# Softmax attention outputs computed feature-major, with the inverse denominators turned and repeated

**Trace summary.** How to read it: one execution, slowest core, us unless ns; L and a number is a source line. 1 busy time by engine, 2 the same in 40 slices (tenths; PEclk the granted TensorE clock), 3 DMA queues, 4 the chain that set the end, 5 groups by cost and what they waited for, 6 DMA issues and landing times.

```text
span 1534.6 us, 26579 instructions
## 1 busy us (share of the span) xinstructions
PE 1519.6 (99%) x10450; PEld 1444.0 (94%) x10450; DVE 934.6 (61%) x1606; ACT 603.2 (39%) x1098; POOL 402.8 (26%) x437
## 2 busy tenths in 40 slices
PE   9999999999999999999999999999999999999998
PEld 6899878999999999999988998799999999999997
DVE  3323676579893279973422347657889723899523
ACT  4322167236452135542222313752454511455412
POOL 3280020444331003222305400305342210122222
PEclk9999999999999999999999999999999999999998
DMA  5321254223243223312233212632333332332222
GB/s 207 122 71 57 84 202 162 67 78 141 106 144 100 72 83 138 111 58 85 79 98 125 76 56 94 234 106 75 110 110 134 115 104 74 106 142 83 63 75 87
DMA packets 44456, 162.54 MB, mean 106 GB/s; under 512 B 5792, under 2 KB 8256, under 8 KB 43264
## 3 DMA queue, kind: packets, MB, share of 16 engines
q1 hardware_dynamic: 39680, 129.70, 25.6%
q0 software_dynamic: 2464, 28.26, 4.8%
q10 hardware_dynamic: 2208, 3.15, 0.6%
HBM read 149.08 MB, written 30.88 MB: 117 GB/s over the span
## 4 chain that ended last, share of the span: by engine, by line
PE 91%; DVE 5%; issue 1%; DMA 1%; ACT 1%; POOL 0%; POOLq 0%; SPq 0%; DVEq 0%
PE PSUM L2327 31%; PE PSUM L1964 30%; PE PSUM L2014 14%; PE PSUM L2039 8%; PE PSUM L1940 5%; DVE XN L1675 1%; PE PSUM L2192 1%; DVE RS L1259 1%; PE PSUM L2254 1%; PE PSUM L2187 1%; PE PSUM L2030 1%; DMA CAV<-ca_v 0%; DMA CAK<-ca_kt 0%; DVE XNL L1635 0%; DVE WL L1254 0%
## 5 line engine op out<-in xcount | busy, mean ns | idle before, releaser
L1254 DVE TENSOR_TENSOR WL<-RAW,WH 128x1024 fp32r<-128x1024 f32 (+2 forms) x140 | 174.1, 1245 | 339.1 <-ACT WH L879 339.1
L879 ACT ACTIVATE WH<-RAW 128x1024 fp32r<-128x1024 f32 (+2 forms) x140 | 129.4, 926 | 481.0 <-PE PSUM L1964 313.4
L2327 PE MATMUL PSUM<-XNH,WH 128*128 128x320 f32 x544 | 168.7, 310 | 0.5 <-DVE WL L1670 0.5
L2327 PE MATMUL PSUM<-XNL,WH 128*128 128x320 f32 x544 | 167.7, 308 | 0.0
L2327 PE MATMUL PSUM<-XNH,WL 128*128 128x320 f32 x544 | 167.6, 308 | 0.0
L1964 PE MATMUL PSUM<-XNH,WH 128*128 128x320 f32 x560 | 128.8, 311 | 1.0 <-DVE XNL L1635 1.0
L1964 PE MATMUL PSUM<-XNL,WH 128*128 128x320 f32 x560 | 127.2, 308 | 0.0
L1964 PE MATMUL PSUM<-XNH,WL 128*128 128x320 f32 x560 | 127.2, 308 | 0.0
L830 POOL COPY TAIL<-GP 128x2 f32 x44 | 25.8, 587 | 383.8 <-DVE GP L1769 340.5
L1964 PE MATMUL PSUM<-YH,WH 128*128 128x320 f32 x544 | 123.7, 308 | 0.0
L1964 PE MATMUL PSUM<-YH,WL 128*128 128x320 f32 x544 | 123.6, 308 | 0.0
(11 more groups left out here) (298 smaller groups left out, 3807.1 us busy)
## 6 DMA issues: line engine op xcount, KB each, us to landing
RAW<-w_gu SPq DMA_DIRECT2D x88, 512.0 KB, 3.9
RAW<-w_in SPq DMA_DIRECT2D x40, 512.0 KB, 3.6
RAW<-w_down SPq DMA_DIRECT2D x32, 384.0 KB, 3.0
RAW<-w_down SPq DMA_DIRECT2D x32, 320.0 KB, 2.9
CAK<-ca_kt SPq DMA_DIRECT2D x16, 512.0 KB, 4.9
CAV<-ca_v SPq DMA_DIRECT2D x16, 512.0 KB, 4.9
RAW<-w_out SPq DMA_DIRECT2D x16, 512.0 KB, 3.6
ca_kt_copy<-ca_kt POOLq DMA_DIRECT2D x16, 512.0 KB, 5.5
```

Source lines behind the costliest of these rows:

```text
L879: nc.scalar.activation(WH[:, s, 0:width], RAW[:, s, 0:width], ACT.Copy).then_inc(hi_ready[s], 1)
L1254: nc.vector.tensor_tensor(WL[:, s, 0:width], RAW[:, s, 0:width], WH[:, s, 0:width].bitcast(F32), ALU.subtract).then_inc(lo_ready[s], 1)
L2327: last = nc.tensor.matmul(out, w[:, P * k:P * (k + 1)], x, start=start and k == 0 and p == 0, stop=stop and k == KT // 2 - 1 and p == 2)
```

**Timings so far.**

- time, median of 3 runs: 1535.18 us (1533.92 to 1537.48)
- profiled execution: own time / span: 1536.24 us / 1534.6 us
- TensorE (PE) busy, share of the span: 1519.6 us, 99%
- VectorE (DVE) busy: 934.6 us, 61%
- ScalarE (ACT) busy: 603.2 us, 39%
- GpSimd (POOL) busy: 402.8 us, 26%
- chain that ended last, by engine: PE 91%, DVE 5%, issue 1%, DMA 1%, ACT 1%

**Task.**

```python
def sink_attention(q, k, v, valid, sinks):
    ...
    p = jnp.exp(s - m)
    denom = jnp.sum(p, axis=-1, keepdims=True) + jnp.exp(sk - m)
    return jnp.einsum('bnkgqt,bntkd->bnqkgd', (p / denom).astype(v.dtype), v)

def bias_attention(q, k, v, valid, bias):
    ...
    p = jax.nn.softmax(s, axis=-1)
    return jnp.einsum('bnhqt,bnthd->bnqhd', p.astype(v.dtype), v)

    mixed = jnp.concatenate([oa, ob, oc], axis=-1)   # retention 384, window 384, chunk-band 256
    hp = hp + mp @ w_out[l]
```

**Change tried.**

- The window and chunk-band outputs are computed with features on partitions: the values are the weights (64 columns a head) and the turned probabilities move (384 columns for a key/value head's three query heads, 128 for a chunk-band head). The two heads of a pair write different partitions of one bank.
- The inverse denominators are written by a reciprocal whose input is repeated 64 times along a head (384 or 256 elements a partition, into SP, three buffers), turned by TensorE (3 or 2 transposes a unit), copied out of PSUM by ScalarE, and multiplied by VectorE with the outputs.
- Before the last unit's output TensorE turns the retention tiles alone (15 transposes a layer). High and low parts of the other tiles are formed from SBUF, in five parts.
- The projection's first matmuls wait for the retention tiles (k = 0), the window tiles (k = 3) and the chunk-band tiles (k = 6) in turn; it uses banks 4 to 7 instead of 0 to 3.

```diff
+            for u in ATT_UNITS[n + 1:n + 2]:
+                for k in repeat_jobs(u):
+                    job(k, "act")
+            if n == len(ATT_UNITS) - 1:
+                for b in range(BLOCKS):
+                    job(("mix", b), "dve")
...
-        MIX_JOBS = [(b, a) for a in range(2) for b in range(BLOCKS if a == 0 else SAMPLE)]
+        MIXED_PARTS = [("swa", 0), ("swa", 1), ("sample", 0), ("ca", 0), ("ca", 1)]
+        REPEATED = [u for u in ATT_UNITS if repeat_jobs(u)]
...
+        def repeated(u):
+            return SP[:, REPEATED.index(u) % 3, :, :]
+        def inverse_columns(u, n):
+            return heads(repeated(u)[:, 0:n // 2, :])
...
# ScalarE
+            def take_repeat(l, u):
+                for k in repeat_jobs(u):
+                    n = G_SWA if u[0] == "swa" else H_CA // 2
+                    att_done.wait(act, l, k)
+                    out_act.done(nc.scalar.activation(repeated(u)[:, 0:n, :], bank(k, P * n)
+                                                      .rearrange("p (s n) -> p s n", s=n), ACT.Copy), k)
...
+                    take_repeat(l, u)
...
-                for b, a in MIX_JOBS:
-                    att_done.wait(act, l, ("mix", b, a))
...
+                for b in range(BLOCKS):
+                    att_done.wait(act, l, ("mix", b))
...
+                for part in MIXED_PARTS:
+                    if part[0] != "sample":
+                        out_dve.wait(act, l, out_jobs((part[0], 1 if part[0] == "ca" else 0))[0])
+                    mixed_hi.done(nc.scalar.activation(mixed_part(XNH, part), mixed_source(part), ACT.Copy), part)
# VectorE, finish_probs
-                    inverse.done(nc.vector.reciprocal(small(u, "inv", 6), small(u, "den", 6)), u)
+                    inverse.done(nc.vector.reciprocal(inverse_columns(u, 6), spread(small(u, "den", 6), [P, 6, HEAD_DIM])), u)
...
-                    inverse.done(nc.vector.reciprocal(small(u, "inv", 4), small(u, "sum", 4)), u)
+                    inverse.done(nc.vector.reciprocal(inverse_columns(u, 4), spread(small(u, "sum", 4), [P, 4, HEAD_DIM])), u)
# VectorE, take_out
-                        inverse.wait(dve, l, u)
+                        out_act.wait(dve, l, repeat_jobs(u)[0])
                         take(l, k, nc.vector.tensor_tensor(
-                            heads(T[:, i, slot:slot + n // 2, :]), bank(k, n * 64).rearrange("p (h d) -> p h d", h=n),
-                            spread(small(u, "inv", n), [P, n, HEAD_DIM]), ALU.mult))
+                            T[:, i, slot:slot + n // 2, :], bank(k, n * 64).rearrange("p (s n) -> p s n", n=P),
+                            repeated(u)[:, 0:n // 2, :], ALU.mult))
# TensorE
+            def repeats(l, u):
+                for key in repeat_jobs(u):
+                    free_bank(l, key)
+                    inverse.wait(pe, l, u)
+                    for s in range(G_SWA if u[0] == "swa" else H_CA // 2):
+                        last = nc.tensor.transpose(bank(key)[:, P * s:P * (s + 1)], repeated(u)[:, s, :], IDENT)
+                    att_done.done(last, key)
...
-                        for g in range(G_SWA):
+                        for kb in range(first, 2):
                             for kv in range(KV_SWA):
-                                out = bank(key)[:, 64 * (2 * g + kv):64 * (2 * g + kv + 1)]
-                                for kb in range(first, 2):
-                                    c = 512 * g + 256 * kv + P * kb
-                                    last = mm(out, PTS[:, c:c + P], T[:, i - 1 + kb, SWA_V, 64 * kv:64 * kv + 64],
-                                              start=kb == first, stop=kb == 1)
+                                rows = slice(64 * kv, 64 * kv + 64)
+                                probs = PTS[:, :].rearrange("p (g n) -> p g n", g=G_SWA)[:, :, 256 * kv + P * kb:][:, :, 0:P]
+                                last = mm(bank(key, G_SWA * P)[rows].rearrange("p (g n) -> p g n", g=G_SWA),
+                                          T[:, i - 1 + kb, SWA_V, rows], probs, start=kb == first, stop=kb == 1)
                     elif kind == "ca":
-                        for h in range(H_CA):
+                        for pair in range(H_CA // 2):
                             for kb in range(i + 1):
-                                c = P * ((i + 1) * h + kb)
-                                last = mm(bank(key)[:, 64 * h:64 * h + 64], ca_turned(i)[:, c:c + P],
-                                          T[:, kb, CA_V + h // 2, 64 * (h % 2):64 * (h % 2) + 64],
-                                          start=kb == 0, stop=kb == i)
+                                for a2 in range(2):
+                                    rows = slice(64 * a2, 64 * a2 + 64)
+                                    c = P * ((i + 1) * (2 * pair + a2) + kb)
+                                    last = mm(bank(key)[rows, P * pair:P * pair + P], T[:, kb, CA_V + pair, rows],
+                                              ca_turned(i)[:, c:c + P], start=kb == 0, stop=kb == i)
...
+            def turn_retention(l):
+                ret_gated.wait(pe, l, "gated")
+                for b in range(BLOCKS):
+                    key = ("mix", b)
+                    free_bank(l, key)
+                    for c in range(3):
+                        last = nc.tensor.transpose(bank(key)[:, P * c:P * c + P], T[:, b, ret_slots(b).start + c, :], IDENT)
+                    att_done.done(last, key)
...
+                    for v in ATT_UNITS[n + 1:n + 2]:
+                        repeats(l, v)
+                    if n == len(ATT_UNITS) - 1:
+                        turn_retention(l)
                     outs(l, u)
```

More of the change, by code:

```diff
@@ L61 @@
 LOWEST = -3.0e38
+OUT_BANK = 4
 TOKEN_SLOTS = 15
@@ L324, in out_jobs, with repeat_jobs @@
             return [({"swa": "swa out", "ca": "ca out", "ca sample": "cas out"}[kind], i)]
+        def repeat_jobs(unit):
+            return [("repeat", *unit)] if unit[0] in ("swa", "ca") else []
         ATT_UNITS = [("ca sample", 0), ("ca", 0), ("ca sample", 1), ("swa", 1), ("ca sample", 2), ("swa", 2), ("ca sample", 3),
@@ L348, in build @@
                 job(("cas back",), "dve")
-        MIX_JOBS = [(b, a) for a in range(2) for b in range(BLOCKS if a == 0 else SAMPLE)]
-        for b, a in MIX_JOBS:
-            job(("mix", b, a), "dve")
+        MIXED_PARTS = [("swa", 0), ("swa", 1), ("sample", 0), ("ca", 0), ("ca", 1)]
+        REPEATED = [u for u in ATT_UNITS if repeat_jobs(u)]
         order = {k: n for n, k in enumerate(jobs)}
-        FIRST_BANK = -len(jobs) % 8
+        FIRST_BANK = (OUT_BANK - len(jobs)) % 8
         att_done = signal("att_done", jobs)
@@ L357, in build @@
         out_act = signal("out_act", [k for k in jobs if taker[k] == "act"])
-        mixed_hi = signal("mixed_hi", ["sample"] + MIX_JOBS)
-        mixed_sample_lo = signal("mixed_sample_lo", ["sample"])
+        mixed_hi = signal("mixed_hi", list(range(BLOCKS)) + MIXED_PARTS)
+        mixed_lo = signal("mixed_lo", MIXED_PARTS)
         RET_STEPS = [[("scores", 0)]]
@@ L599, in small, with mixed_part, mixed_source @@
             return SM[0:rows, ATT_UNITS.index(u) % 4, ("shift", "sum", "sink", "den", "inv").index(what), 0:n]
+        def repeated(u):
+            return SP[:, REPEATED.index(u) % 3, :, :]
+        def inverse_columns(u, n):
+            return heads(repeated(u)[:, 0:n // 2, :])
+        def mixed_part(x, part):
+            kind, pair = part
+            if kind == "sample":
+                return mixed_cols(x, SAMPLE, 3, 5)
+            first, n = (3, G_SWA) if kind == "swa" else (3 + G_SWA, H_CA // 2)
+            start = block_start(2 * pair)
+            return x[:, first:first + n, start:start + 2 * P].rearrange("p s (b n) -> p s b n", b=2)
+        def mixed_source(part):
+            kind, pair = part
+            if kind == "sample":
+                return MS[:, :, :]
+            first, n = (SWA_OUT, G_SWA) if kind == "swa" else (CA_OUT, H_CA // 2)
+            return T[:, 2 * pair:2 * pair + 2, first:first + n, :].rearrange("p b s n -> p s b n")
         def spread(ap, shape):
@@ L1050, in _ @@
                             hi(l, OUT_UNIT + m)
[L1051 to L1054, removed]
-                    att_done.wait(act, l, ("mix", b, a))
[L1056 to L1059, removed]
+                for b in range(BLOCKS):
+                    att_done.wait(act, l, ("mix", b))
+                    src = bank(("mix", b), 3 * P).rearrange("p (t n) -> p t n", t=3)
+                    mixed_hi.done(nc.scalar.activation(mixed_cols(XNH, b, 0, 3), src, ACT.Copy), b)
+                att_done.wait(act, l, out_jobs(ATT_UNITS[-1])[-1])
+                for part in MIXED_PARTS:
+                    if part[0] != "sample":
+                        out_dve.wait(act, l, out_jobs((part[0], 1 if part[0] == "ca" else 0))[0])
+                    mixed_hi.done(nc.scalar.activation(mixed_part(XNH, part), mixed_source(part), ACT.Copy), part)
```

(26 more changed lines are left out.)

**Forecast.** TensorE was taken as the bound, with VectorE and ScalarE feeding it with little time to spare. Some 10 us saved against 12 us late gave +2 us a layer, +4 us in all: 1539 us, range 1525 to 1548.

**Outcome.** New time over old: 1.004, so close to no change.

| | before | after |
|---|---|---|
| time, median | 1535.04 us (7 runs) | 1541.19 us (7 runs, 1539.02 to 1541.98) |
| ratio to before | | 1.004, 95% interval 1.003 to 1.005: slower by 0.4% |
| profiled span | 1534.6 us | 1539.3 us |

A forecast was written before the change was run, and what follows sets the result against it.

The forecast's parts named there:

- Outputs with values as weights: Window and chunk-band outputs on TensorE: 1.6 us a window unit, about 0.3 us per two chunk-band matmuls; saves 4.5 plus 3.5 us.
- 20 transposes added, 20 taken away: TensorE's transposes: repeating the inverses adds 20, the end of the layer loses 20, so no net cost.
- The hand-over: From the last window output's end to the projection's first product: shortened from 7.05 to about 5 us.
- VectorE's inverses: Reciprocals over 384 or 256 elements on VectorE: about 2.5 and 1.7 us instead of 0.2, 15 us more a layer.
- The first inverse: Directly ahead of VectorE's copy of F, for which TensorE already waits 0.51 us: +1.5 us.
- The second inverse: On VectorE, delays window scores whose exponentials were read as arriving just in time: +1.5 us.
- All inverses together: VectorE's wide reciprocals make TensorE 12 us late: 1.5, 1.5 and 9 us, after idle time absorbs some 2.5 us.
- +2 us a layer: Net over each layer: 12 us late against 10 us saved, so +4 us in all.
- saving and lateness: The two sides of the sum per layer: some 10 us shed by TensorE, 12 us late through VectorE's inverses.

**Why the prediction held in direction and nearly in size, and where its terms were off.**

The forecast was 1539 us, slower, and the time is 1541.19 us. The main cause is the one forecast. The inverse denominators are written 64 times along a head by the reciprocals themselves, and these, over 384 and 256 elements, take 2553 and 1751 ns against 192 and 177 ns for 6 and 4. That puts 15.7 us a layer on VectorE, and TensorE waits for it. With the reciprocals kept short and their results copied 64 times instead (360 and 294 ns), and nothing else altered, the changed kernel took 1527.4 us: 13.8 us less, and 0.5% below the kernel before (0.9951, 0.9935 to 0.9966).

The mechanism was right. That the size came so near is in part luck, as the runs show: with short reciprocals the rest of the change brought 3.7 us a layer, where the forecast had 10, and the wide reciprocals then cost 6.9 us a layer, where it had 12. Both were too large, and the errors nearly cancelled. Term by term, from the first layer's timelines:

- *Outputs with values as weights should fall to 1.6 us a window unit and 0.3 us a pair of chunk-band matmuls, together 8 us a layer.* Right. A window unit went from 2.89 to 1.51 us, a chunk-band unit of six pairs from 2.89 to 1.53 us. The first layer's outputs went from 19.2 to 11.8 us in the changed kernel, part of it at the lower clock, and to 10.8 us in the one with short reciprocals, whose clock stayed up in that layer. The pairs of 64-column weights did run side by side: in the changed kernel's trace the records of two matmuls of 384 columns start 6 ns apart, at 230.70 us, and the next two only at 231.07 us.
- *20 transposes added, 20 taken away: even.* Off by 1 us a layer. The inverses' turns took 3.2 us, about 0.16 us a transpose in their small groups, and those left out at the end saved 2.2 us.
- *The hand-over from the last window output to the first product shrinks from 7.05 to about 5 us, which adds 2 us to the saving.* It shrank to 3.7 us (265.01 to 268.68), but as a term of its own this was the step that failed. Of the 3.4 us, 2.2 us are transposes left out and 0.9 us the faster last output, both in the sum already; only 0.3 us of shorter waits are new. TensorE's real saving was about 7.7 us a layer (8.4 + 2.2 - 3.2, and 0.3 us of waiting), not 10.
- *VectorE's inverses take 2.5 and 1.7 us, 15 us a layer more.* Right, 15.7 us. Between 256 and 384 elements the reciprocal's time grows by 6.3 ns an element (1751 to 2553 ns), while that of the copy grows by 0.5 ns (294 to 360 ns).
- *The first inverse delays VectorE's copy of F, the input projection's last results, by 1.5 us.* Shown: TensorE's wait for it went from 0.51 to 2.05 us, and with that inverse moved behind the copy it was 0.43 us and the kernel 4.0 us faster (1537.2 us).
- *The second inverse delays the window scores, by 1.5 us.* The size was near, the path another. TensorE waited 1.13 us for VectorE's scaling of the first chunk-band output, which stood behind that inverse (212.65 to 215.20 us), and with short reciprocals that wait was gone. Its waits for exponentials of window scores, three of about 0.35 us in the layer, are not the inverse's doing, for with short reciprocals there are five.
- *All inverses together make TensorE 12 us late a layer.* In the first layer TensorE came 10.5 us late: its first product started 2.8 us later in spite of 7.7 us shed. That is 6.1 us more idle time outside the hand-over's shorter waits (the longest piece 2.57 us, for the last window unit's inverse, which TensorE now has to turn), 4.2 us by which scores and turns of probabilities were drawn out, and 1.0 us of outputs at the lower clock, less 0.8 us on the sample units and the rest. Not all of it is the reciprocals' doing: with these short, the first product started 6.7 us earlier, and the rest of the lateness stayed.
- *+2 us a layer.* It was 2.8 us in the first layer and 2.1 us in the second of the profiled executions, and 6.15 us for the whole by the medians. In the first layer the saving was put 2.3 us too large and the lateness 1.5 us, and the 0.8 us between these errors is what 2.8 us are above 2.

The prediction also treated saving and lateness as independent terms, and they are not. The wide reciprocals alone, put into the kernel before, cost 6.1 us (1540.85 against 1534.71 us). The rest of the change, with short reciprocals and copies, gave 7.3 us back. By simple addition the whole would be 1.2 us faster, and it is 6.2 us slower. The difference of 7.4 us is as much as the rest of the change brought by itself. The waits fit a simple reading: where VectorE is already last, a faster TensorE only waits longer, and the new turns make it wait for inverses that it never read before (2.57 us a layer in the changed kernel, 0.60 us with short reciprocals, none with wide reciprocals in the kernel before). How the 7.4 us divide between the two was not measured. Had the kernel with the wide reciprocals alone been asked for, 12 us a layer would have given 24 us, and that is far off.

The extra bank jobs and the round trip over ScalarE are not the cause of the slowdown. With short reciprocals TensorE sheds about 15 us in both layers and only 7.3 us show. That kernel still has 3.9 us of waits in the first layer where the kernel before has 2.0, its turns of probabilities take 15.1 us instead of 13.9, and VectorE carries 2.6 us of copies a layer. Which of these, the jobs, the round trip or the copies, takes the rest was not tried and stays open.

**What to carry to other kernels.**

When work moves off the busiest engine, look at the instruction that the new layout needs on its neighbour, and price it per element: a reciprocal repeated 64 times by its input's pattern was paid for all 384 elements, 2.55 us, while a short reciprocal and a broadcast copy of its results took 0.55 us. Then ask whether the busiest engine now reads something that only the neighbour read before, for that turns slack of the neighbour into a wait (here 2.57 us a layer, where TensorE waited for no inverse before). Two terms of a sum that cover the same stretch (an operation's saving, and the shortening of the interval in which it stands) may be counted only once.

**What the runs showed of the hardware.**

- After a wait of 2.57 us in the first layer of the changed kernel TensorE's granted clock stood at 0.56 and 0.59 in the windows 260 to 262 and 262 to 264 us, and 32 records took 2.98 instead of 1.97 us. With 2.4 us of matmuls that nobody reads put into that wait, 0.25 us of it was left and the clock stayed at 1.00 in both layers. The kernel gained nothing that could be measured (1540.11 against 1541.19 us), as VectorE ended the next wait, of 0.96 us.
- The same wait for F, 2.05 and 2.02 us in the two layers of the change, was followed by no fall in the first and by a mean of 0.58 over 960 to 964 us in the second. In the run with the added matmuls, which is the same program up to that place, the clock fell behind the wait for F in the first layer (0.50 over 204 to 206 us), and the work from there to the long wait took 1.5 us longer. With short reciprocals no wait near the end of the second layer was longer than 0.60 us, and the clock fell there too (0.59 and 0.55 over 1004 to 1008 us); 32 records took 3.52 us, against 1.97 us in the first layer. So the length of a wait alone does not settle whether the clock falls.
- In the changed kernel two float32 matmuls with 64-column weights that write different output partitions ran side by side: their records start 6 ns apart at 230.70 us, and four such matmuls with 384 moving columns took 1.51 us.
